# Expert layers of a two-block transformer: two experts to a block of 128 rows, with whole fp32 products from the loaded weights

**Trace summary.** One profiled execution on the slowest core, in us unless ns is written; L12 is line 12 of the kernel. 1 busy time (PEld: TensorE's weight loads), 2 busy tenths in 40 slices (PEclk: granted clock), 3 DMA queues, 4 the chain that ended last, 5 costly groups with the idle time before them and its releaser, 6 DMA issues.

```text
span 2750.1 us, 30874 instructions
## 1 busy us (share of the span) xinstructions
PE 2490.7 (91%) x11476; PEld 2003.7 (73%) x11476; DVE 1844.5 (67%) x2251; ACT 1344.8 (49%) x1807; POOL 205.8 (7%) x216
## 2 busy tenths in 40 slices
PE   6699999799886999997996899999897889899997
PEld 5488888587674888884665688887665767788886
DVE  5589999655664999996873655456883874644345
ACT  4288888535512888885531333223432653423321
POOL 1122221100000222211000000000000000000000
PEclk9799999899977999998996899999998999999999
DMA  5499990621064999815220244342210003223220
GB/s 203 167 376 369 368 337 24 218 96 60 1 247 179 365 369 364 308 47 234 73 76 15 85 153 139 125 148 94 78 61 16 1 19 135 85 92 110 93 95 31
DMA packets 99796, 416.45 MB, mean 151 GB/s; under 512 B 25528, under 2 KB 25888, under 8 KB 60336
## 3 DMA queue, kind: packets, MB, share of 16 engines
q1 hardware_dynamic: 71024, 373.27, 37.3%
q0 software_dynamic: 28624, 41.20, 4.2%
HBM read 479.12 MB, written 48.23 MB: 192 GB/s over the span
## 4 chain that ended last, share of the span: by engine, by line
PE 74%; DVE 16%; ACT 3%; DMA 3%; issue 2%; SPq 0%; POOL 0%; DVEq 0%; ACTq 0%; POOLq 0%
PE psum L108 21%; PE psum L109 21%; PE psum L110 21%; PE psum L829 3%; DVE w_low L279 2%; PE psum L1675 2%; DMA raw<-in_ada 1%; ACT w_high L257 1%; DVE w_low L1019 1%; DVE rg_in L2348 1%; PE psum L550 1%; DMA rows<-in_rows 1%; DVE ada_sums L1710 1%; DVE gla_head L2348 1%; PE psum L846 1%
## 5 line engine op out<-in xcount | busy, mean ns | idle before, releaser
L279 DVE TENSOR_TENSOR w_low<-raw,w_high 128x2048 fp32r<-128x2048 f32 (+1 forms) x212 | 477.7, 2263 | 279.6 <-ACT w_high L257 258.9
L257 ACT ACTIVATE w_high<-raw 128x2048 fp32r<-128x2048 f32 (+1 forms) x212 | 399.7, 1890 | 366.2 <-PE psum L110 295.7
L108 PE MATMUL psum<-x_high,w_high 128*128 128x512 f32 x848 | 348.4, 411 | 16.5 <-DVE x_low L1019 9.3
L109 PE MATMUL psum<-x_high,w_low 128*128 128x512 f32 x848 | 339.8, 401 | 0.0
L110 PE MATMUL psum<-x_low,w_high 128*128 128x512 f32 x848 | 337.7, 398 | 0.0
L108 PEld LDWEIGHTS psum<-x_high,w_high 128*128 128x128 f32 x848 | 160.9, 190 | 64.2 <-ACT u_tile L1805 7.0
L108 PE MATMUL psum<-w_high,mlp_high 128*128 128x512 f32 x512 | 199.7, 390 | 1.2 <-DVE mlp_low L1019 1.2
L108 PE MATMUL psum<-w_high,xg_high 128*128 128x512 f32 x476 | 193.8, 407 | 6.2 <-DVE xg_low L940 6.2
L109 PE MATMUL psum<-w_high,mlp_low 128*128 128x512 f32 x512 | 199.3, 389 | 0.0
L110 PE MATMUL psum<-w_low,mlp_high 128*128 128x512 f32 x512 | 199.2, 389 | 0.0
L109 PEld LDWEIGHTS psum<-x_high,w_low 128*128 128x128 f32 x848 | 160.5, 189 | 43.7 <-issue 6.1
(11 more groups left out here) (561 smaller groups left out, 5309.0 us busy)
## 6 DMA issues: line engine op xcount, KB each, us to landing
raw<-in_moe SPq DMA_DIRECT2D x137, 1024.0 KB
raw_extra<-in_moe SPq DMA_DIRECT2D x100, 1024.0 KB
raw<-in_mlp SPq DMA_DIRECT2D x64, 1024.0 KB
raw<-in_ada SPq DMA_DIRECT2D x48, 1024.0 KB
raw<-in_evin SPq DMA_DIRECT2D x10, 1024.0 KB
rows<-in_rows POOLq DMA_DIRECT2D x18, 512.0 KB, 4.5
raw<-in_foxqk SPq DMA_DIRECT2D x8, 1024.0 KB
xn_rows<-xn_tiles POOLq DMA_DIRECT2D x9, 512.0 KB, 2.9
```

Of the source, the lines that this page charges most:

```text
L108: pe.matmul(out, ah, bh, start=first, stop=False)
L109: pe.matmul(out, al, bh, start=False, stop=False)
L257: act.activation(wh[:, 0:w], raw[:, 0:w], ACT.Copy).then_inc(*k.A.step("high", c))
L279: dve.tensor_tensor(wl[:, 0:w], k.RAW[k.RAW_AT[c]][:, 0:w], wh[:, 0:w].bitcast(F32), ALU.subtract).then_inc(*k.V.step("low", c))
```

**Starting point.**

| | us |
|---|---|
| median of 3 runs | 2735.89 |
| lowest, highest run | 2735.56, 2749.95 |
| span of the profiled execution | 2750.1 |
| experts of layer 0, first transpose to start of the last product | 126.93 to 508.71 |
| experts of layer 1, the same | 874.44 to 1246.78 |

**Computes.**

```
def hierarchical_moe(h, ...):                # per layer: 32 experts in 4 groups of 8
    g_sel = argmax(softmax(x @ wr_g + br_g))                  # top-1 group
    top_v, top_i = top_k(logits of that group's 8 experts, 2) # top-2 experts in it
    gate = w_g * softmax(top_v)
    y = (silu(x @ w_gate[e]) * (x @ w_up[e])) @ w_down[e]     # 1024 -> 256 -> 1024
    out[token] += gate * y
```

**Modification.** Experts are handled in pairs. A block of 128 rows now holds 64 places of one expert and 64 of the next. There are 48 half blocks, 32 fixed and 16 for experts with more than 64 rows, so 24 pairs in each layer (`PAIR_ORDER`: after the first three, one of the eight run-time pairs and two fixed pairs by turns). The rows of expert `e` of a pair are the stationary operand's columns 0 to 63 or 64 to 127, and its products write PSUM partitions 0 to 63 or 64 to 127. Nothing is split any more in these stages: PE multiplies turned rows and raw chunks as whole fp32, four products in a row for one chunk, then four for the other expert's. The split slots and the place of `x_high` become raw slots, 16 in all. Down follows in the next turn, not the one after. Copies out of PSUM are shared by ACT and DVE. The table has 26 entries where it had 42.

```diff
-NBLK = 40
-TABW = NBLK + 2
+BROWS = P // 2
+OVER = 2 * (SEQ + META) // BROWS
+NBLK = NE + OVER
+PAIRS = NBLK // 2
+TABW = PAIRS + 2
...
+            for w in range(SPLIT_SLOTS):
+                for i in range(2):
+                    r = RAW_SLOTS + 2 * w + i
+                    raw_age[r], raw_holds[r] = n - 2 + (w_age[w] + SPLIT_SLOTS) / (n + SPLIT_SLOTS + 1), w_holds[w]
+            for r in range(RAW_IN_W, MOE_RAWS):
+                raw_age[r], raw_holds[r] = n - 1 + (r - RAW_IN_W + 1) / 8, after_route(L, r)
...
+def after_route(L, r):
+    if r >= RAW_IN_X or (L == 1 and r >= RAW_IN_W + 2):
+        return [("route done", L)]
+    return [("used", 0)] if L == 0 else [("used", ("hold", "attend"))]
...
-    split_high(k, act, c + 1)
...
-    split_high(k, act, c + MOE_LOOK)
...
-    split_low(k, dve, c0)
...
+    def whole(out, count, shift, scale):
+        dve.tensor_scalar(out, count, shift, scale, ALU.add, ALU.mult).then_inc(*V.step())
+        dve.wait_ge(*V.now())
+        dve.tensor_scalar(out, out, ROUND, -ROUND, ALU.add, ALU.add).then_inc(*V.step())
...
-    split_low(k, dve, c0 + 1)
...
-    split_low(k, dve, c0 + MOE_LOOK)
...
+PAIR_ORDER = [0, 1, 2] + [p for i in range(PAIRS - FIXED_PAIRS) for p in (FIXED_PAIRS + i, 2 * i + 3, 2 * i + 4) if p < FIXED_PAIRS or p == FIXED_PAIRS + i]
+MOE_ORDER = [(2 * p + e, part) for p in PAIR_ORDER for part in range(3) for e in range(2)]
...
     def gate_up(j, part):
-        c = moe_chunk(L, c0, j, part)
-        wh, wl = chunk_pair(k, pe, c)
-        for f in range(4):
-            w = slice(f * HALF, f * HALF + HALF)
-            mm = products(pe, k.PS[:, 2 + 4 * (j % 2), :], k.XGH[j % 2][:, 4 * part + f, :], k.XGL[j % 2][:, 4 * part + f, :],
-                          wh[:, w], wl[:, w], part == 0 and f == 0, part == 1 and f == 3)
-        mm.then_inc(*T.step("used", c))
+        chunks = [moe_chunk(c0, j, part, e) for e in range(2)]
+        pe.wait_ge(*k.after("moe x", L, j, part))
+        for e, c in enumerate(chunks):
+            for f in range(4):
+                if f == 0:
+                    pe.wait_ge(*k.after("raw", c))
+                mm = pe.matmul(k.PS[sides[e], 2 + 4 * (j % 2), :], k.XGT[j % 2][:, 4 * part + f, sides[e]],
+                               k.RAW[k.RAW_AT[c]][:, f * HALF:(f + 1) * HALF], start=(part == 0 and f == 0), stop=(part == 1 and f == 3))
+                if f == 3:
+                    mm.then_inc(*T.step("raw free", c))
```

More of the change, by code:

```diff
@@ new lines, in place_chunks @@
+            for r in range(RAW_IN_W, MOE_RAWS):
+                raw_age[r], raw_holds[r] = n - 1 + (r - RAW_IN_W + 1) / 8, after_route(L, r)
+        r = min((s for s in raw_age if L is not None or s < RAW_SLOTS), key=lambda s: raw_age[s])
+        k.RAW_AT[c], k.RAW_AFTER[c] = r, raw_holds.get(r, [])
+        raw_age[r], raw_holds[r] = n, [("raw free", c)]
+        if L is not None:
+            if c == k.MOE0[L] + MOE_CHUNKS - 1:
+                for w in range(SPLIT_SLOTS):
+                    halves = (RAW_SLOTS + 2 * w, RAW_SLOTS + 2 * w + 1)
+                    w_age[w], w_holds[w] = max(raw_age[h] for h in halves), [x for h in halves for x in raw_holds[h]]
+        elif isinstance(c, int):
+            w = min(range(SPLIT_SLOTS), key=lambda s: w_age[s])
+            k.W_AT[c], k.W_AFTER[c] = w, w_holds[w]
+            w_age[w], w_holds[w] = n, [("used", c)]
@@ L214, in load_chunk @@
+def after_route(L, r):
+    if r >= RAW_IN_X or (L == 1 and r >= RAW_IN_W + 2):
+        return [("route done", L)]
+    return [("used", 0)] if L == 0 else [("used", ("hold", "attend"))]
 def load_chunk(k, sync, c):
     r = k.RAW_AT[c]
[L216 to L219, removed]
+    for label in k.RAW_AFTER[c]:
+        if label[0] == "route done":
+            for kind in ("scalar", "vector", "tensor", "gpsimd"):
+                sync.wait_ge(*k.after("end", k.ROUTE_STAGE[label[1]], kind))
+        else:
+            sync.wait_ge(*k.after(*label))
@@ L223, in load_chunk @@
         return
-    if r >= RAW_SLOTS and (prev is None or prev < k.MOE0[L]):
-        for kind in ("scalar", "vector", "tensor", "gpsimd"):
-            sync.wait_ge(*k.after("end", k.ROUTE_STAGE[L], kind))
     src, w = k.CH[c]
     if src is None:
+        L = moe_layer(k, c)
         over, part = k.OVERFLOW[c]
@@ L245, in split_high @@
         k.high_next += 1
+        if c not in k.W_AT:
+            continue
         act.wait_ge(*k.after("raw", c))
-        if k.W_PREV[c] is not None:
-            act.wait_ge(*k.after("used", k.W_PREV[c]))
+        for label in k.W_AFTER[c]:
+            act.wait_ge(*k.after(*label))
         w = k.CH[c][1]
@@ L694, in route_vector @@
     dve.wait_ge(*V.now())
[L695 to L698, removed]
+    whole(nb, cnt, -0.5 * (BROWS + 1), 1.0 / BROWS)
     dve.wait_ge(*V.now())
-    dve.tensor_scalar(nb, nb, -1.0, 0.0, ALU.add, ALU.max).then_inc(*V.step())
+    dve.tensor_scalar(nb, nb, 0.0, None, ALU.max).then_inc(*V.step())
     dve.wait_ge(*V.now())
@@ L712, in route_vector @@
     dve.wait_ge(*V.now())
[L713 to L716, removed]
+    whole(pb, pos, -0.5 * (BROWS - 1), 1.0 / BROWS)
     dve.wait_ge(*V.now())
-    dve.scalar_tensor_tensor(out=pos, in0=pb, scalar=float(-P), in1=pos, op0=ALU.mult, op1=ALU.add).then_inc(*V.step())
+    dve.scalar_tensor_tensor(out=pos, in0=pb, scalar=float(-BROWS), in1=pos, op0=ALU.mult, op1=ALU.add).then_inc(*V.step())
     blk = k.BLK[:, 0:T, :]
@@ L849, in down @@
     def down(j):
[L850 to L860 removed]
+        chunks = [moe_chunk(c0, j, 2, e) for e in range(2)]
+        pe.wait_ge(*k.after("hidden out", L, j))
+        for half in range(2):
+            if j:
+                pe.wait_ge(*k.after("moe y", L, j - 1, half))
+            for e, c in enumerate(chunks):
+                for f in range(2):
+                    if half == 0 and f == 0:
+                        pe.wait_ge(*k.after("raw", c))
+                    mm = pe.matmul(k.PS[sides[e], 4 + half, :], k.HT[:, f, sides[e]],
+                                   k.RAW[k.RAW_AT[c]][:, f * D + half * HALF:f * D + half * HALF + HALF], start=(f == 0), stop=(f == 1))
+                    if half and f:
+                        mm.then_inc(*T.step("raw free", c))
+            if half == 0:
+                mm.then_inc(*T.step("down", L, j, 0))
+        T.mark("down", L, j, 1)
     turn_rows(0)
[L863 to L865 removed]
+    for j in range(PAIRS + 1):
+        if j < PAIRS:
             if j >= 2:
```

204 lines of the change are left out of this document (88 added, 116 removed).

**After the run.** New time over old: 0.9637, so faster.

| | before | after |
|---|---|---|
| median, us | 2736.05 | 2637.10 |
| lowest, highest of 4 runs | 2735.56, 2749.95 | 2634.67, 2647.02 |
| ratio, 95% interval | | 0.9637 [0.961, 0.9663] |
| span of the profiled execution | 2750.1 | 2645.0 |
| experts of layer 0, first transpose to start of the next work | 126.93 to 508.94 | 125.78 to 461.12 |

The change saves 99 us. Executions of one kernel lie at two levels, 10 to 14 us apart (before 2735.6 to 2736.2 and 2749.95, after 2634.7 to 2637.8 and 2647.02), and the profiled ones of both kernels stand at the upper one, so spans are compared with spans. The forecast was 2552, with a range up to 2630: the time lies 85 us above the forecast and 7 above the range. (The experts here end where the first product of other work starts, 0.2 us behind the last start of the earlier trace rows.)

A forecast was written before the change was run, and what follows sets the result against it. PE sets the pace, with transfers right behind. Layer 0 saves 91 us (PE the later) and layer 1 93 (DMA the later): 184 off the median 2735.9 gives 2552 us, range 2495 to 2630.

The forecast's parts named there:

- PE with the change: Expert products: 24 whole fp32 products at 0.44 us plus transposes make 11.7 us a pair, 281 us a layer.
- The bounds of 0.33 and 0.50 us: Expert products: 0.33 us each if one in four overlaps its neighbour, 0.50 if changing column width costs a little.
- The rule that it was weighed against: Skill's rule: true fp32 takes four passes, rounded one, so a whole product costs more than the three it replaces.
- The rival of the two halves side by side: Expert products overlap at seams, one in four: 9.0 us a pair, 2537 us; chance 0.17 together with faster chunks.
- The four passes as a rival: Expert products at 0.92 us each, a pair 23 us, about 3090 us in all; chance 0.02.
- Transfers: Expert weight loads: 2.82 us a chunk, 294 us a layer with rows; DMA the later in layer 1, ending at 1154.
- the second case: Experts: halves side by side, or chunks 10% faster than 2.82 us, with both about 2485 us; chance 0.17.
- The rival of transfers in the way: Experts: late gathers and scatters and costlier chunks leave PE waiting in gaps, 2590 to 2680 us; chance 0.15.
- Routing: Before layer 0's experts: three splits leave the chain, 6.8 us, given back to a later first gather; start at 127.
- The half clock: Expert products on 64 columns run at 1.2 GHz: 23.2 us a pair, 3093 us in all; chance 0.07.

The follow-up runs named there:

- full width: Changed kernel with both experts' products on all 128 columns, writing all 128 partitions into one sum; 3031.59 us.
- same half: Changed kernel with both experts' 64-column products on the same half of the columns from each layer's third pair on; 2997.53 us.
- by one: Changed kernel with the two experts' products alternating one by one, in gate-and-up and down; 2548.18 us, ratio 0.9315.
- late loads: All twelve slots beyond the four old ones wait for routing's end: changed kernel 2650.66 us; kernel alternating product by product 2558.24 us.
- by two: Changed kernel with the experts' gate-and-up products alternating by two instead of four, down left as it was; 2550.5 us, ratio 0.9328.
- two seams: Changed kernel with the next pair's row transposes moved between gate-and-up and down; 2730.15 us.
- early six: Kernel alternating product by product, with the six slots of the split weights taken first in each layer; 2539.71 us, ratio 0.9286.

**Why the prediction was wrong.**

**The step that failed is the price of a product in "PE with the change".** It took eight records for eight products, 0.44 us each, and let no two of them run side by side. They are four products: `ada_rows` issues four for a chunk, and its line has 192 records for 96 products. A whole product costs 0.86 us, at 128 columns (full width) and at 64 (same half). The bounds of 0.33 and 0.50 us, built on the same misreading, held no value that was true of a product. What the runs showed in its place is 12 x 0.86 = 10.3 us for the products of a pair, two at a time, and a lag of 1.77 us ahead of the second half, so 13.57 us a pair and not 11.7. What would have told is a count: records of a line against instructions in the code. The order listing counts instructions and the trace counts records, and here the trace has twice as many.

**The rule that it was weighed against was right.** The Trainium skill, "FP8 and Floating Point Precision", section "TensorE Precision Notes", gives true fp32 four passes, and 0.86 us is 3.7 times the 0.23 us between rounded products. The doubt went to the wrong side: "0.44 is two times 0.23" was a check of a number already misread.

**The rival of the two halves side by side was true as well**, and the two errors nearly cancelled. Products cost twice the forecast, and two run at a time. What was left is the lag: by one, a pair takes 11.70 us, the forecast's figure, and the total is 2548 beside the forecast's 2552. That is luck: half the price and no overlap cancel each other. The rival spoke of overlap "at the seams", one product in four; in truth the order delays the second half only at its start, and from there both halves run at once through a whole pair. Its price, 9.0 us a pair, rested on the same 0.44. Of the Trainium skill's "TensorEngine Tiling (Array Packing)", section "Key Properties", the first half, tiles in different columns in parallel, is shown by the records 0.05 us apart. For the second, the drain at a change of tiling, the runs leave no more than the 0.30 us a pair that same half takes beyond full width. The forecast had 0.1 us for these changes.

**The four passes as a rival** had the price of a product and 3090 us; full width, which is that case, took 3032. It was given a chance of 0.02 on the strength of the misread row.

**Transfers.** The step said that DMA would be the later one in layer 1. It isn't: its share is 0.85 from 950 to 1050 us, both layers last 335 us, no wait for a chunk stands between 812 and 1140 us, and the kernel with late loads loses 3.6 us. In the kernel by one, with the pair at the forecast's 11.7 us, the step is right in kind: layer 1 has three waits for chunks, 3.1 us, and lasts 7.6 us longer than layer 0; the forecast had 11. A chunk of 1.0486 MB cost 1.0486 / 30.04 x 76.6 = 2.67 us in the changed kernel, and 1.0486 / 36.49 x 89.2 = 2.56 by one, where 2.82 was taken:

```profile
q1 hardware_dynamic: 4116, 30.04, 76.6%
...
q1 hardware_dynamic: 5009, 36.49, 89.2%
```

(Changed kernel and kernel by one, 200 to 300 us; against the earlier trace rows.) So the faster chunks that stood beside the second case came, by 9% with full queues, where 10% was supposed; in the changed kernel, where PE is the bound, they bring nothing. Whether it is DVE and ACT, no longer reading the chunks, that makes them faster was not tried. (The "16 products" at 852.83 are 16 records too, of eight products; the chunk is free half-way through either way.) The rival of transfers in the way shows nowhere: behind the first pair of a layer PE never waits for gathered rows.

**Routing.** The start of layer 0's experts was put at 127, with the splits' gain given back to a late gather. It is 125.78, by that mechanism: the gather of 8.32 us stands on the chain, where the earlier trace rows have a split:

```profile
111.37 4.52 PE psum L618 x20
...
117.33 8.32 DMA xg<-xn_rows,table
125.78 1.96 PE psum L861 x8
```

Between the layers 21.1 us went, where the forecast had 22: both waits for chunks and the three splits are gone from the chain.

```profile
771.78 9.80 PE psum L1691 x16
...
791.71 3.66 PE psum L618 x16
795.37 8.24 PE psum L1691 x16
...
805.54 1.08 PE psum L861 x8
```

**The half clock** fell: at 64 of 128 columns the granted clock is 1.00 in every stretch above, and from 200 to 300 us of same half, where one half alone is used.

Put right in one term, the forecast's own sum holds: 127 + 3.5 + 24 x 13.57 + 6.6 = 462.8 for the end of layer 0, measured 461.1. The miss is 2 x 24 x 1.87 = 90 us of pairs, less the 11 by which layer 1 was to be held up by DMA: 79, as the spans say (184 - 105). The medians miss by 6 us more (85), since they moved 99 us where the spans moved 105.

**What to carry to other kernels.**

Before a duration from a trace becomes a price, count the records of its line against the instructions that the code issues; a number that agrees with a theory is no count. Where two products can run on different halves of the columns, issue them alternately, one or two at a time: runs of four cost 1.8 us each time both halves start level. Here that was 90 us, nearly as much again as the 99 that the change saved. Loading earlier paid where DMA was nearly the bound: between latest and earliest loads lie 13 us of the experts' time in the kernel whose DMA share is 0.98, and the latest cost 3.6 us in the one at 0.85. Before two single times are compared, compare the stretches of the program that the edit doesn't touch: here one of them differs by 11 us between executions.

**What the runs showed of the hardware that was not expected.**

- A whole fp32 product is two PE records 0.43 us apart, 0.86 us together, at 128 and at 64 columns alike. With 36 streamed columns it is two records as well (the router of layer 1 issues 32 products and leaves 64 records), while a transpose leaves one.
- PE starts a product of the free half past one that waits for the busy half (by two, 259.71 and 259.72 us), but in a run of four the other half's first product waits until one alone is left waiting (257.19 us, not 255.41). So a product can start ahead of one that stands before it in the program.
- Products on 64 columns among transposes on 128 take 0.30 us a pair more than products on 128 (21.99 us on the same half, 21.69 at full width).
- The same work between the layers takes 10.6 us more in some executions than in others, by the clock. The router's products of layer 1, 36 columns wide, run in the changed kernel's execution with the granted clock at 0.50 (1.2 GHz) to the end; in the kernel by one it rises to 1.00 on the way. Timeline of PE, the records of the last 16 of them in the one and in the other:

```profile
764.90 6.88 PE L580 MATMUL psum<-router_w,xf 128*128 128x36 f32 x32
...
711.07 3.66 PE L580 MATMUL psum<-router_w,xf 128*128 128x36 f32 x32
```

From the first transpose of that stretch to the table product it is 40.7 us with the low clock (750.98 to 791.71) and 30.1 us in the other (701.67 to 731.80). Of the profiled executions after the change, the changed kernel's, full width's, two seams' and both with late loads have the low clock here, and 343 to 345 us between the layers' experts; same half, by one, by two and early six have the rise, and 332 to 335. PE stood idle before the stretch for 6.5 to 7.1 us where the clock stayed low, and for 4.6 (by one) to 7.3 (by two) where it rose, so that wait does not decide it. What does was not tried. Executions without a profile can be put to one or the other by their times alone. The prediction left the 14 us of the kernel before alone, and took the sum from the median.
